# Attention values folded by a product with two stacked identities, and V split by GpSimd between the weights

**Profile.** How to read it: one execution, slowest core, us unless ns; L and a number is a source line. 1 busy time by engine, 2 the same in 40 slices (tenths; PEclk the granted TensorE clock), 3 DMA queues, 4 the chain that set the end, 5 groups by cost and what they waited for, 6 DMA issues and landing times. The chain is left out here.

```text
span 3656.3 us, 48441 instructions
## 1 busy us (share of the span) xinstructions
PE 3349.8 (92%) x19532; PEld 3021.6 (83%) x19532; DVE 1516.3 (41%) x2567; ACT 1022.2 (28%) x2218; POOL 1394.8 (38%) x804
## 2 busy tenths in 40 slices
PE   4997888979999999999988978998899999999996
PEld 2986777867899998889988767886789999899996
DVE  3115666654323423433333156876433333352223
ACT  2323455554200101300014234776320010120001
POOL 2210588910545454445431202000054445455441
PEclk7998999989999999999999989998999999999998
DMA  6204554522322223322223145112232222242221
GB/s 208 68 24 145 164 158 142 165 87 75 121 70 77 80 79 89 106 79 76 75 69 104 44 124 138 30 26 65 76 124 76 75 70 79 78 131 86 78 75 64
DMA packets 400317, 338.21 MB, mean 92 GB/s; under 512 B 109784, under 2 KB 327592, under 8 KB 400096
## 3 DMA queue, kind: packets, MB, share of 16 engines
q1 hardware_dynamic: 249808, 233.18, 20.8%
q10 hardware_dynamic: 150288, 101.93, 9.6%
HBM read 283.19 MB, written 51.87 MB: 92 GB/s over the span
## 5 line engine op out<-in xcount | busy, mean ns | idle before, releaser
L592 POOL TENSOR_SCALAR w_hi<-raw 128x1024 fp32r<-128x1024 f32 (+2 forms) x400 | 435.3, 1088 | 2153.1 <-PE ps L609 2042.9
L594 POOL TENSOR_TENSOR w_lo<-raw,w_hi 128x1024 fp32r<-128x1024 f32 (+2 forms) x400 | 967.5, 2419 | 33.4
L607 PE MATMUL ps<-ht_lo,w_hi 128*128 128x320 f32 x2816 | 874.2, 310 | 4.9 <-DVE ht_lo L1362 3.0
L608 PE MATMUL ps<-ht_hi,w_lo 128*128 128x320 f32 x2816 | 872.4, 310 | 0.0
L609 PE MATMUL ps<-ht_hi,w_hi 128*128 128x320 f32 x2816 | 872.3, 310 | 0.0
L607 PE MATMUL ps<-w_lo,ht_hi 128*128 128x512 f32 (+2 forms) x2040 | 788.3, 386 | 57.7 <-DVE ht_lo L1362 22.2
L608 PE MATMUL ps<-w_hi,ht_lo 128*128 128x512 f32 (+2 forms) x2040 | 781.8, 383 | 0.0
L609 PE MATMUL ps<-w_hi,ht_hi 128*128 128x512 f32 (+2 forms) x2040 | 780.1, 382 | 0.0
L607 PEld LDWEIGHTS ps<-ht_lo,w_hi 128*128 128x128 f32 x2816 | 530.8, 189 | 8.1 <-DVE ht_lo L1362 3.8
L608 PEld LDWEIGHTS ps<-ht_hi,w_lo 128*128 128x128 f32 x2816 | 531.0, 189 | 1.6
L609 PEld LDWEIGHTS ps<-ht_hi,w_hi 128*128 128x128 f32 x2816 | 530.7, 188 | 0.0
(11 more groups left out here) (130 smaller groups left out, 3571.1 us busy)
## 6 DMA issues: line engine op xcount, KB each, us to landing
raw<-in_w_gate_dram SPq DMA_DIRECT2D x88, 512.0 KB, 3.8
raw<-in_w_up_dram SPq DMA_DIRECT2D x88, 512.0 KB, 3.8
raw<-in_w_down_dram SPq DMA_DIRECT2D x88, 512.0 KB, 3.5
raw<-in_w_mod_dram SPq DMA_DIRECT2D x80, 512.0 KB, 4.2
x_rows<-tokm ACTq DMA_DIRECT2D x30, 512.0 KB, 5.1
x_old<-x_rows ACTq DMA_DIRECT2D x30, 512.0 KB, 4.2
kv_rows<-stage ACTq DMA_DIRECT2D x20, 512.0 KB, 3.3
tokm<-in_w_mod_dram SPq DMA_DIRECT2D x4, 2048.0 KB
```

Source lines behind the costliest of these rows:

```text
L592: pool.tensor_scalar(hi, r, 1.0, 0.0, ALU.mult, ALU.add).then_inc(s_whi, 1)
L594: pool.tensor_tensor(lo, r, hi.bitcast(F32), ALU.subtract).then_inc(s_w, 1)
L607: pe.matmul(out, lhs[0], rhs[1], start=first, stop=False)
L608: pe.matmul(out, lhs[1], rhs[0], start=False, stop=False)
```

**Timings so far.**

- time, median of 3: 3656.64 us (3654.88 to 3659.1)
- profiled execution, own time: 3658.1 us
- its span: 3656.3 us
- PE / PEld busy in the span: 3349.8 us (92%) / 3021.6 us (83%)
- DVE / ACT / POOL busy in the span: 1516.3 / 1022.2 / 1394.8 us
- 404 to 780 us, attention of layer 0: PE / DVE / ACT / POOL busy: 329.19 / 257.34 / 224.79 / 281.94 us of 376
- 2229 to 2536 us, attention of layer 1: PE / DVE / ACT / POOL busy: 265.69 / 229.52 / 218.72 / 20.45 us of 307
- o_low<-ps of ACT (L1171): 160 instructions, median 315 ns
- V's low halves on DVE (L1532), 128x512: 16 instructions, 692 to 2706 ns
- float32 products ps<-tokm,cols (L632), 32 in the program: 64 PE records and 64 weight loads
- transposes of the values (L767), 160 in the program: 160 PE records and 160 weight loads

**Reference program.**

```python
def _mla_attention(q_nope, q_rope, k_nope, k_rope, val):
    B, S, H, _ = q_nope.shape
    nb = S // Q_BLOCK
    scale = 1.0 / math.sqrt(QK_NOPE + QK_ROPE)
    ...
    def block(args):
        qn_b, qr_b = args
        s = (jnp.einsum('bqhd,bkhd->bhqk', qn_b, k_nope)
             + jnp.einsum('bqhd,bkd->bhqk', qr_b, k_rope))
        p = jax.nn.softmax(s.astype(jnp.float32) * scale, axis=-1)
        return jnp.einsum('bhqk,bkhd->bqhd', p.astype(val.dtype), val)

    out = lax.map(block, (qn, qr))
    ...
def _mixer(h, w_in, g_q_a, w_q_b, g_kv_a, w_kv_b, g_sgu, w_spatial, b_spatial, g_out_a, g_out_b, w_out):
    z = h @ w_in
    ...
    attn = _mla_attention(q_nope, q_rope, k_nope, k_rope, val)
    sgu = _spatial_gating(jax.nn.gelu(u), _rmsnorm(jax.nn.gelu(v), g_sgu), w_spatial, b_spatial)
    merged = jnp.concatenate([_rmsnorm(attn, g_out_a), _rmsnorm(sgu, g_out_b)], axis=-1)
    return merged @ w_out

def _trunk(x, c, params):
    cs = jax.nn.silu(c)
    for l in range(DEPTH):
        mod = (cs @ w_mod[l] + b_mod[l])[:, None, :]
        sh1, sc1, ga1, sh2, sc2, ga2 = jnp.split(mod, N_MOD, axis=-1)
        h = _rmsnorm(x, g_pre_mix[l]) * (1 + sc1) + sh1
        m = _mixer(h, ...)
        x = x + ga1 * _rmsnorm(m, g_post_mix[l])
        h = _rmsnorm(x, g_pre_ffn[l]) * (1 + sc2) + sh2
        f = (jax.nn.silu(h @ w_gate[l]) * (h @ w_up[l])) @ w_down[l]
        x = x + ga2 * _rmsnorm(f, g_post_ffn[l])
    return x
```

**Change tried.** The values of a block are no longer transposed by the identity and then added by ScalarE and VectorE. TensorE multiplies the copied values by `fold`, a 128x64 matrix of two identities on top of each other, which turns them back and adds the low part to the high part in one float32 product of 64 columns. ScalarE's scaling of the low part goes; VectorE's scaling and adding becomes a scaling alone. VectorE builds `fold` once at the start. V's high and low halves are both made by GpSimd, between pieces of the weights, at places given by `v_before`; ScalarE loads the next head's V at step 6 of a head instead of step 4.

```diff
--- before.py
+++ after.py
@@ -93,7 +93,7 @@
         x_old = sb("x_old", [P, 2, HB])
         stage = sb("stage", [P, D])
         tbank = sb("tbank", [P, 2, HB])
-        o_low = sb("o_low", [P, 2, VD])
+        fold = sb("fold", [P, VD])
         sgu_row = sb("sgu_row", [P, DB])
         squares = sb("squares", [P, 2, HB], mybir.dt.bfloat16)
         v_smp = sb("v_smp", [P, TS, P], F32R)
@@ -342,7 +342,7 @@
 
         NPREP = 5
         PREP_AT = {2 * i: i for i in range(NPREP)}
-        V_PROMPT_AT, V_SAMPLE_AT = 8, 4
+        V_LOAD_AT = 6
 
         PREP_TILES = [[(1, t) for t in range(4)], [(0, t) for t in range(4)], [(0, t) for t in range(4, 8)], [(1, t) for t in range(4, 8)],
                       [(0, 8), (0, 9), (1, 8), (1, 9)]]
@@ -370,6 +370,20 @@
                     MOD_END[n] = len(MOD_WITHIN) + len(MOD_END)
         assert len(MOD_WITHIN) + len(MOD_END) == NLH
 
+        MOD_STEP = {i: n for d in (MOD_WITHIN, MOD_END) for n, i in d.items()}
+        V_AT = sorted([(10 * h + 3, h, 1) for h in range(H)] + [(10 * h - 2, h, 0) for h in range(H)])
+
+        def v_before(l, kind, c, k):
+
+            if kind == "mod":
+                if c < 2:
+                    return 0 if c and k == 0 else -10
+                a, b = MOD_STEP[2 * c - 3], MOD_STEP[2 * c - 1]
+                return a + k * (b - a) / 4
+            if kind == "block" and c in (6, 7):
+                return (8, 28)[c - 6] if l else MOD_STEP[NLH - 2 * (7 - c) - 1]
+            return NS if kind == "gate_up" else -10
+
         def prep_at(n):
 
             if 1 < n < NS + 2:
@@ -378,7 +392,7 @@
                     return h + 1, PREP_AT[s]
             return None
 
-        def o_place(i): return 256 + i * P
+        def o_place(i): return 256 + i * VD
 
 
         s_raw = [sem(f"raw_loaded{i}") for i in range(RAW_SLOTS)]
@@ -444,7 +458,7 @@
         s_ot = sem("values_copied")
         s_tr = sem("values_transposed")
         s_ri = sem("sums_inverted")
-        s_oh = sem("low_half_scaled")
+        s_fold = sem("fold_ready")
         s_od = sem("attention_rows")
         s_gl = sem("gate_row_loaded")
         s_gr = sem("gate_row_ready")
@@ -558,7 +572,24 @@
 
                 after_product(pool, ("z", l, b, NT - 1) if b < 4 else ("qkv", l, NT - 1, 2 * (b - 4) + 1) if b < 6 else ("outp", l, NT - 1, b - 6))
 
+            def v_split(l, h, part):
+                v, t0, t1 = ((v_prm(h % 2), 0, TP), (v_smp, TP, NT))[part]
+                pool.wait_ge(s_hv, 16 * (l * H + h + 1))
+
+                blocks = (l * H + h - 1 + part) * NBLK
+                if blocks > 0:
+                    pool.wait_ge(s_pv, blocks)
+                hi = v[:, :, 0:VD]
+                pool.tensor_scalar(hi, v_raw[:, t0:t1, :], 1.0, 0.0, ALU.mult, ALU.add).then_inc(s_vh, 1)
+                pool.wait_ge(s_vh, 2 * (l * H + h) + part + 1)
+                pool.tensor_tensor(v[:, :, VD:2 * VD], v_raw[:, t0:t1, :], hi.bitcast(F32), ALU.subtract).then_inc(s_vl, 1)
+
+            v_done = 0
             for i, (src, m, n, (hi, lo), (kind, l, b)) in enumerate(pieces):
+                k = i - min(j for j in range(max(0, i - 8), i + 1) if pieces[j][4] == pieces[i][4])
+                while v_done < (l + 1) * len(V_AT) and V_AT[v_done % len(V_AT)][0] <= v_before(l, kind, b, k):
+                    v_split(l, *V_AT[v_done % len(V_AT)][1:])
+                    v_done += 1
                 pool.wait_ge(s_raw[i % RAW_SLOTS], 16 * (i // RAW_SLOTS + 1))
 
                 if kind == "block":
@@ -763,8 +794,10 @@
                         pe.wait_ge(s_od, n)
                     pe.wait_ge(s_htl, transposed[0])
                     transposed[1] += 1
+                    if n == 0:
+                        pe.wait_ge(s_fold, 1)
                     for i in range(2):
-                        ins = pe.transpose(ps[:, 7, o_place(i):o_place(i) + P], ot_buf[n % 2][:, i * P:(i + 1) * P], ident[:, :])
+                        ins = pe.matmul(ps[:, 7, o_place(i):o_place(i) + VD], ot_buf[n % 2][:, i * P:(i + 1) * P], fold[:, :], start=True, stop=True)
                     ins.then_inc(s_tr, 1)
 
                 def modulation(i, blocks):
@@ -1117,16 +1150,6 @@
                     c0 = c * HB + i % 2 * 256
                     act.dma_start(mod_d[lm, :, c0:c0 + 256], stage[0:2, i % 2 * 256:(i % 2 + 1) * 256]).then_inc(s_modst[i % 2], 16)
 
-                def v_hi(h, part):
-
-                    if part:
-                        if l * H + h:
-                            act.wait_ge(s_pv, (l * H + h) * NBLK)
-                        act.activation(v_smp[:, :, 0:VD], v_raw[:, TP:NT, :], ACT.Copy).then_inc(s_vh, 1)
-                    else:
-                        act.wait_ge(s_hv, 16 * (l * H + h + 1))
-                        act.activation(v_prm(h % 2)[:, :, 0:VD], v_raw[:, 0:TP, :], ACT.Copy).then_inc(s_vh, 1)
-
                 def exponentials(h, s):
                     u = (l * H + h) * NU + s
                     act.wait_ge(s_max, u + 1)
@@ -1159,17 +1182,6 @@
                     if n >= 2:
                         act.wait_ge(s_tr, n - 1)
                     act.activation(ot_buf[n % 2], ps[:, 6, 0:256], ACT.Copy).then_inc(s_ot, 1)
-
-                def low_half(h, b):
-                    n = (l * H + h) * NBLK + b
-                    act.wait_ge(s_tr, n + 1)
-                    act.wait_ge(s_ri, n + 1)
-                    if n:
-                        act.wait_ge(s_od, n)
-                    for i in range(2):
-                        c = 8 + 2 * (n % 2) + i
-                        ins = act.activation(o_low[:, i, :], ps[:, 7, o_place(i) + VD:o_place(i) + P], ACT.Copy, scale=stat[:, c:c + 1])
-                    ins.then_inc(s_oh, 1)
 
                 def attention_squares(n):
 
@@ -1191,8 +1203,6 @@
                             load_qk(prep_at(n)[0] + 2)
                     if l == 0 and n in MOD_WITHIN:
                         modulation_low(MOD_WITHIN[n])
-                    if n >= 5 and n % 2:
-                        low_half(STEPS[n - 5][0], STEPS[n - 5][1] // 2)
                     if n % 2 == 0 and n >= 8 and STEPS[n - 8][0] == H - 1:
                         attention_squares((n - 8) // 2)
                     if n >= 4 and n % 2 == 0:
@@ -1203,14 +1213,8 @@
                         exponentials(*STEPS[n])
                     if n == 0:
                         load_qk(1)
-                    if n == 1:
-                        v_hi(0, 0)
-                    if n < NS and STEPS[n][1] == V_SAMPLE_AT:
-                        v_hi(STEPS[n][0], 1)
-                        if STEPS[n][0] + 1 < H:
-                            load_v(STEPS[n][0] + 1)
-                    if n < NS and STEPS[n][1] == V_PROMPT_AT and STEPS[n][0] + 1 < H:
-                        v_hi(STEPS[n][0] + 1, 0)
+                    if n < NS and STEPS[n][1] == V_LOAD_AT and STEPS[n][0] + 1 < H:
+                        load_v(STEPS[n][0] + 1)
                     if l == 0 and n in MOD_WITHIN:
                         modulation_store(MOD_WITHIN[n])
                     if l == 0 and n in MOD_END:
@@ -1334,6 +1338,8 @@
                 dve.tensor_scalar(x_tile(t), first_place(t), c, None, ALU.mult).then_inc(s_xn, 1)
 
             dve.memset(eps_c, EPS).then_inc(s_eps, 1)
+            dve.wait_ge(s_const, 16 * 5)
+            dve.tensor_tensor(fold[:, :], ident[:, 0:VD], ident[:, VD:P], ALU.add).then_inc(s_fold, 1)
             for n, key in enumerate(FIRST_MOD):
                 if n < 2:
                     first_rows(n)
@@ -1526,11 +1532,6 @@
                     hi, lo = prep_dst(h, i)
                     dve.tensor_tensor(lo, prep_src(h, i), hi.bitcast(F32), ALU.subtract).then_inc(s_htl, 1)
 
-                def v_lo(h, part):
-                    v, t0, t1 = ((v_prm(h % 2), 0, TP), (v_smp, TP, NT))[part]
-                    dve.wait_ge(s_vh, 2 * (l * H + h) + part + 1)
-                    dve.tensor_tensor(v[:, :, VD:2 * VD], v_raw[:, t0:t1, :], v[:, :, 0:VD].bitcast(F32), ALU.subtract).then_inc(s_vl, 1)
-
                 def row_max(h, s):
                     u = (l * H + h) * NU + s
                     dve.wait_ge(s_s, u + 1)
@@ -1557,11 +1558,12 @@
 
                     n = (l * H + h) * NBLK + b
                     q0 = BLKS[b][2]
-                    dve.wait_ge(s_oh, n + 1)
+                    dve.wait_ge(s_tr, n + 1)
+                    dve.wait_ge(s_ri, n + 1)
                     for i in range(2):
                         c = 8 + 2 * (n % 2) + i
-                        ins = dve.scalar_tensor_tensor(tokm[:, 0, q0 + i, h * VD:(h + 1) * VD], ps[:, 7, o_place(i):o_place(i) + VD],
-                                                       stat[:, c:c + 1], o_low[:, i, :], ALU.mult, ALU.add)
+                        ins = dve.tensor_scalar(tokm[:, 0, q0 + i, h * VD:(h + 1) * VD], ps[:, 7, o_place(i):o_place(i) + VD],
+                                                stat[:, c:c + 1], None, ALU.mult)
                     ins.then_inc(s_od, 1)
 
```

(6 more changed lines are left out.)

**Estimate beforehand.** The prediction took TensorE to bound both attention stretches, with V's work coming off its path. It summed -17 us gained, +2 us for the fold and +6 us for late weights to about -9 us: 3647 us, range 3632 to 3662.

**After the run.** About level: a run takes 0.41% less time than it did.

The changed kernel takes 3641.28 us (median of 5, 3639.56 to 3644.81) against 3656.64 us: ratio 0.9959, 95% interval 0.9947 to 0.997, 15 us faster with an interval of 11 to 19 us. Its profiled execution took 3643.7 us, span 3641.9 us. The page after: the span, PE's share and the two groups of GpSimd's weight splits.

What follows compares the result with a forecast made beforehand.

Steps and rivals of the forecast that it cites:

- 17 us gained: Both layers: V's work off the path, some 10 us in layer 0 and 6 us in layer 1, plus starts and tails.
- 8 us lost: Both layers: 2 us for the fold's extra weight loads and about 6 us for modulation products made late by GpSimd's splits.
- one gain of 6 us: Layer 1's attention: V's work off ScalarE and VectorE saves 0.4 us and as much again per head, 8 heads.
- V's work in layer 0: Layer 0's attention: moving V's halves saves about 1.1 us per prompt half and 0.4 us per sample half, some 10 us.
- late weights: Layer 0: GpSimd gets 18 us of V's splits, so some weight splits make a modulation product late, about 6 us lost.
- V's prompt halves: Layer 0's attention: about 1.1 us gained for each of 7, from a wait of 1.66 us less 0.47 us.
- the sample halves: Layer 0's attention: 0.4 us gained for each sample half of V taken off the path.
- Layer 1's heads: Layer 1's attention: 0.4 us (0.93 less 0.53) and as much again around short sample steps, 8 heads, some 6 us gained.
- Starts and tails: Starts and tails of both layers' attention: 1 to 2 us gained.
- The fold's cost: Each attention block: four weight loads instead of two, 0.28 us per block, mostly absorbed by waits; 2 us counted.
- The rival with the cost exposed and the weights late in full: Layer 0's chunks take GpSimd's 18 us, 40 blocks the fold's 11 us, against 17 us gained: 3669 us; slower given 0.17.

**Why the prediction had the direction and too small a size.**

The forecast was 3647 us, a gain of 9 us made of 17 us gained and 8 us lost; measured were 3641.3 us and a gain of 15 us (11 to 19). The direction holds, and the range held the time. The sum behind it was partly right by compensation: one gain of 6 us did not exist, and two gains that were put at 1 to 2 us or left out stood in for it.

**The main cause** is not one term but three, which traces cut at common events show. PE waited less for the modulation rows in layer 0's attention, which went from 371.9 us to 368.5 us at the same granted clock (0.99; a second trace of the kernel before took 376.0 us, 4 us of them in two heads in which TensorE's clock was lower). The tails behind the two attentions went from 32.3 and 32.1 to 29.3 and 29.4 us. And layer 1's attention started faster: its first head took 37.5 us in place of 42.2. Folding the two parts by a product alone gave 7.3 us, V's halves on GpSimd alone 8.0 us and holding w_out's pieces of layer 1 alone 3.3 us, each give or take 3 us.

**V's work in layer 0, forecast at 10 us gained and 6 us lost to late weights**: right in kind, too large in the gain. With V's halves moved to GpSimd alone (and the next head's V loaded two steps later, as in the change), PE's waits for the modulation rows fell from 30.2 to 22.8 us, 7 us in place of 10, and its waits for GpSimd's weights rose from 2.0 to 7.1 us, 5 us of the 6 forecast. That leaves 2 us net, and layer 0's attention took 370.3 us in place of 371.9 us. The gain was oversized at V's prompt halves: 1.1 us were forecast for each, the difference between a wait of 1.66 us and the usual 0.47 us. But with the prompt half gone from VectorE that wait is still 1.12 us, since a longer wait recurs at that step for another reason; the eight waits there fell from 12.4 to 9.3 us together, 0.4 us each. Behind the sample halves the waits fell by 0.5 us each, 0.4 forecast. In the changed kernel, with the fold, the waits for rows are 17.1 us and those for weights 6.4 us. GpSimd's splits of V took 0.62 + 1.29 us for a prompt half, as scaled, and 0.30 + 0.46 us for a sample half, half as much again as scaled, 21 us in layer 0 in place of 18; they ate into its own wait for loads, 26.9 to 12.7 us in the middle of the stretch.

**Layer 1's heads, forecast at 6 us over 8 heads**: this step failed. PE's wait of 0.93 us once per head was put down to V's halves, since they stood near it. With V's halves alone on GpSimd it is 0.93 us as before, beside a usual 0.53 us as before; with the fold it is 0.71 beside 0.36 us. So the excess has nothing to do with V's halves. It recurs where the short sample steps end and the next head begins; what makes it is not shown. The seven heads after the first take 241.5 us in the kernel before and in the changed one, 241.3 to 241.6 us over eight traces, with the fold, with V moved, with both and with neither. ScalarE and VectorE had room for that work behind products that PE ran anyway.

**Starts and tails, forecast at 1 to 2 us**: this term was mis-sized, and it is where the missing 6 us and more are. At the tail there is no PE work to hide behind. The scaling of the low part stood ahead of the addition, the sums of squares and the root of the mean square that the output's rows wait for; from the last copy to that root it was 4.36 us and became 3.06 us, and from the last row maximum to that copy 5.3 us became 4.5 us. Every trace with the fold has these 2.1 us per tail (1.8 against the quickest traces without it); the rest of the 3 us that the tails lost is within the spread of traces. With the fold alone the two tails lost 1.9 and 1.7 us.

**The pieces of w_out**, which the change delays in layer 1 because V of heads 1 and 3 is split ahead of them, were in no term of the sum. With that delay alone the first head took 36.9 us, and the kernel 3.3 us less (0 to 6.6). The cause is DMA traffic, not the contention of the two engines: with GpSimd kept as busy as before, but on one piece that was already loaded, the first head still took 36.95 us, though VectorE's first operations on SBUF there stayed as slow as before. The small loads of q, kv and rope rows landed in 4.4, 4.9 and 3.0 us where w_out's five loads of 512 KB had made it 6.7, 6.6 and 7.0 us. PE idled 4.6 us in the first head in place of 7.8 us, and its own products took 2 us less, at a mean clock of 0.92 in place of 0.85. That the fewer waits raised the clock is not shown: with V alone moved, PE idled only 5.3 us there, and the clock was 0.84. Beside the other two parts the delay is worth less: with w_out's pieces early again, the changed kernel's first head took 38.7 us and its start 1.0 us more, 2.2 us together, and the total, 0.9961 of before in place of 0.9959, does not resolve it.

**The fold's cost, forecast at 0.28 us per block and mostly absorbed**: absorbed it was, and smaller. With the fold alone the waits that follow it shrank from 0.53 to 0.35 us in layer 1 and from 0.47 to 0.28 us in layer 0, so the fold takes 0.18 to 0.19 us of PE more than the two transposes, inside waits. The rival with the cost exposed and the weights late in full, 3669 us, did not come about; with the fold alone the kernel was 7.3 us faster.

**TensorE's clock** was in no term either. Over 33 executions of the kernel before, the mean granted clock was 0.9592 of full speed; it was 0.9612 over 11 with the fold alone and 0.9606 over 5 of the changed kernel. Span times one minus clock gives the time lost at the low clock: 149.0, 141.6 and 143.4 us. So nearly all that the fold alone gained, and by this estimate some 5 us of the changed kernel's 15, is less time lost there. Shorter tails, in which the clock is low for 20 to 24 us, account for a part of it; the rest is open, and may be chance.

**What to carry to other kernels.**

Work taken from an engine that waits anyway is worth nothing in the steady state, even where a longer wait stands right beside it; find out whether that wait recurs at the same place for another reason. Cost the ends of a stage by themselves, since the same 0.5 us per block that was hidden in 40 blocks was worth some 2 us behind the last one. And when a change moves work on a side engine, ask which prefetches that engine releases: here the later split of a weight kept 2.5 MB of loads out of the first head's way.

**What the runs showed of the hardware.**

A float32 product with a 64-column operand and 128 columns of weights shows two records, each with its own weight load (columns: minimum, median and maximum ns):

```profile
L800 PEld LDWEIGHTS ps<-fold,tokm x320: 186/191/338, 416.9 to 2513.0; 128*128 128x128 f32 x160
L800 PE MATMUL ps<-fold,tokm x320: 217/275/422, 417.0 to 2513.1; 128*128 128x64 f32 x160
```

The four weight loads of a block start about 0.11 us apart. From the first product of the four to the one behind them 0.39 us pass (527.97 to 528.36 us), where the two transposes took 0.22 us (530.27 to 530.49 us in the kernel before).

VectorE's operations with two SBUF inputs are held up by GpSimd's weight splits, and those with a PSUM input are not. One that begins while GpSimd works ends 0.1 to 0.6 us after GpSimd's instruction does. A rotation of 128x128 takes 0.29 us alone. In the run in which GpSimd splits one loaded piece over and over it took 2.34 us, until 2228.75 us, and GpSimd's instruction beside it ended at 2228.60 us:

```profile
2226.11 2.49 POOL L597 TENSOR_TENSOR w_lo<-raw,w_hi 128x1024 fp32r<-128x1024 f32 x1
```

One that begins just before GpSimd's keeps its 0.69 us, and GpSimd's takes 2.90 us where 2.40 us is usual (kernel before, layer 0):

```profile
435.80 0.69 DVE L1532 TENSOR_TENSOR ht_lo<-tokm,ht_lo 128x512 fp32r<-128x512 f32 x1
435.82 2.90 POOL L594 TENSOR_TENSOR w_lo<-raw,w_hi 128x1024 fp32r<-128x1024 f32 x1
```

V's low half of 128x512 at the start of layer 1 took 2.36 us beside the splits and, with the splits held back, this:

```profile
2245.31 0.69 DVE L1534 TENSOR_TENSOR ht_hi<-tokm,ht_hi 128x512 fp32r<-128x512 f32 x1 [0.81 <-ACT ht_hi L1130]
```

The difference against the high half read from PSUM, 128x512 too, took 0.67 to 0.69 us in both layers, with GpSimd busy and idle. The Trainium skill, GPSIMD Engine Reference, Specifications, has GpSimd's SBUF interfaces "Shared with VectorE (contention with DVE instructions in a 2-port perf mode or with two SBUF inputs)"; these traces agree.
